# Differential-attention mixers: four projection groups, three weight splits, a key copy and two memsets moved

## The chip, the cores and the metric

One core of a Trainium2 chip runs one program that computes the whole network in a single launch. The metric is the device time of that launch in microseconds (us), lower is better. The kernel before takes 2705.47 us, the median of three runs (2702.37, 2705.47, 2709.46).

The engines are named as the profile names them: PE (matrix multiply, with its weight loads as PEld), DVE (VectorE), ACT (ScalarE), POOL (GpSimd), and SP, whose queue issues the weight DMAs.

## The reference, cut to what matters

A sequence of 512 tokens of width 1024 passes one first block and then four layers. Each layer is a mixer and a gated feed-forward net; the mixers are diff, stick, window, diff. The change touches only the two diff mixers (layers 0 and 3):

```python
def diff_attention(h, w_qkv, lam, subln, rel_bias, lambda_init):
    q, k, v = jnp.split(h @ w_qkv, [qk_w, 2 * qk_w], axis=-1)
    # 8 heads, each with two queries and two keys of 64, and one value of 128
    ...
    s = jnp.einsum('bqhjd,bkhjd->bhjqk', qb, k) * scale + bias
    s = jnp.where(dist >= 0, s, NEG)
    p = jax.nn.softmax(s, axis=-1)
    a = p[:, :, 0] - lam_full * p[:, :, 1]
    return jnp.einsum('bhqk,bkhe->bqhe', a, v)
...
o = rmsnorm(o, subln) * (1.0 - lambda_init)
```

All of it is float32.

## The kernel before

**Three passes.** A float32 product is made of three matmuls of rounded operands. Every weight piece (128 x 2048 numbers, one DMA of 1024 KB) is split: ACT writes the high half whi (`split_hi`, L1297), then POOL writes the low half wlo in four pieces of 512 columns (L1246), in the order of the weight pieces and each as soon as ACT's half is there. PE waits for a piece's wlo before it touches the piece (`wait_piece`, L500; in `project` at L930). Three buffers rotate, so the DMA of a piece is issued when the piece three before it is used up.

**A diff mixer** has 12 weight pieces: for each pair of heads two pieces that give queries and keys (`qk`) and one that gives values (`v`). Its head is called tile t, 0 to 7. For each tile PE computes scores of four query blocks i = 0 to 3, each for two softmaxes (`stacked_pair`: L1003 with the keys' high half k_hi, L1004 with their low half k_lo), turns the normed weights by transposes (`turn`, L1008), multiplies by the values (`pv`, L1047) and sums squares (`squares`).

**Work between.** PE never computes these alone: the projections of later heads are cut into groups (three matmuls of 512 columns for queries and keys, six of 256 for values; a group is one step of `project`), and `Work.fill` puts groups between the scores. `STARTS["diff"]` (L167) says how many groups are done before tile t's scores begin: 26 for tile 0. Two groups stand after each pair of score blocks; after the last, groups up to two short of the next start, then `turn(t)`, which waits block by block for the normed weights. Groups 0 to 15 are piece 0, 16 to 31 piece 1 (into the bank `turn`), 32 to 47 the value piece 2. Before group 32 PE waits for piece 2's wlo and transposes r (`turn_r`, L585).

**DVE** takes finished projections from PSUM (`take_diff`: q_d and k_d at L2190, v at L2184), computes low halves of queries (L2225) and keys (k_lo, L2232), takes the scores (L2256), and after ACT's exponentials makes reciprocals (L2277, L2279), scales the second softmax (L2283, four blocks) and combines both (the norm, L2289, four blocks). It copies the product from PSUM (od, L2269). In every tile but the last it takes the next tile's keys, `take_diff(3t + 3)`, between scaling and norm.

**ACT** computes high halves of queries (L1560) and keys (k_hi, L1566, L1568), the exponentials (L1553), copies of turned weights, and the weight splits. Where a split stands is written by hand: `HI_AT["diff"]` (L175) maps a piece of the mixer to (tile, place); place 0 is a tile's beginning, 1 follows the exponentials and every even tile's queries, 2 stands ahead of the keys. Piece 2 is split right after tile 0's keys.

```python
for i in range(TT):
    stacked_pair(b, t, i, CAUSAL_W[i])
    work.fill(2)
```

Of the kernel before, what the change touches and what calls it, by code (L numbers as in the profile page):

```python
# [146 lines left out]
def some_after(table, unit, first=0):  # L147
# [16 lines left out]

SUMS_AHEAD = 2

STARTS = {"diff": (26, 48, 72, 94, 118, 141, 166, 185), "stick": (24, 46, 68, 91, 115, 139, 163, 181),  # L167
          "window": (30, 44, 60, 68, 76, 84, 92, 100)}

K_UNIT = [6 * (t // 2) + 2 * (t % 2) + 1 for t in range(TILES)]  # L170
# [1 line left out]
WINDOW_Q_UNIT = [2, 3] + [t + 4 for t in range(2, TILES)]  # L172
WINDOW_V_UNIT = 5

HI_AT = {"diff": {3: (0, 1), 4: (1, 0), 5: (1, 2), 6: (2, 1), 7: (3, 0), 8: (3, 2), 9: (4, 1), 10: (5, 0),  # L175
                  11: (5, 2), 12: (6, 1), 13: (7, 0), 14: (8, 0)}}
HI_AT["stick"] = {**HI_AT["diff"], 14: (8, 1)}
HI_AT["window"] = {4: (0, 1), 5: (1, 2), 6: (4, 0), 7: (6, 0), 8: (7, 2)}


# [102 lines left out]
def half_of(j):  # L283

    return slice(64 * j, 64 * j + 64)
# [1003 lines left out]
def scalar_program(act, m, d, st, plan, n_pieces, out):  # L1289
# [280 lines left out]
    def mix_diff(b, layer):  # L1570
        scale = 1.0 - lambda_init(layer)
        queries_high(b, 0)
        act.wait_ge(m["bias_stored"], 32)
        load_bias(0)
        load_bias(1)
        keys_high(b, 0)
        split_hi(b, 2)
        for t in range(TILES + 2):
            hi_at(b, "diff", t, 0)
            if 1 <= t < TILES + 1:  # L1580
                act.wait_ge(m["turned"], b.at("turned", t))
                if t >= 3:
                    act.wait_ge(m["pv_done"], b.at("pv_done", t - 2))
                act.activation(m.aT[(t - 1) % 2][:], m.turn[:, 0:PACKED], ACT.Copy).then_inc(m["at_ready"], 1)
            if 2 <= t:
                h = t - 2
                act.wait_ge(m["on_ready"], b.at("on_ready", h + 1))
                act.activation(m.oh[:, h, :], m.od[h % 3][:], ACT.Copy, scale=scale).then_inc(m["oh_ready"], 1)
            if t < TILES:
                for i in range(TT):  # L1590
                    tile_exps(b, t, i, lambda j: m.e[t % 2][j], CAUSAL_W, BLOCK_OFF)
                if t + 2 < TILES:
                    load_bias(t + 2)
            if t % 2 == 0 and t + 1 < TILES:
                queries_high(b, t + 1)
            hi_at(b, "diff", t, 1)
            if 1 <= t < TILES + 1:
                h = t - 1
                act.wait_ge(m["o_taken"], b.at("o_taken", h + 1))
                if h >= 2:  # L1600
                    act.wait_ge(m["osum_done"], b.at("osum_done", h - 1))
                act.activation(m.sq[:, h % 2, :], m.od[h % 3][:], ACT.Square).then_inc(m["osq_ready"], 1)
            if t % 2 and t + 1 < TILES:
                queries_high(b, t + 1)
            hi_at(b, "diff", t, 2)
            if t + 1 < TILES:
                keys_high(b, t + 1)
            if 1 <= t < TILES + 1:
                h = t - 1
                act.wait_ge(m["ov_ready"], b.at("ov_ready", h + 1))  # L1610
                act.activation(m.ov[h % 2][:], m.ov[h % 2][:], ACT.Ln).then_inc(m["oln_ready"], 1)
                act.wait_ge(m["oln_ready"], b.at("oln_ready", h + 1))
                act.activation(m.ov[h % 2][:], m.ov[h % 2][:], ACT.Exp, scale=-0.5).then_inc(m["ors_ready"], 1)
# [168 lines left out]
def vector_program(dve, m, st, plan):  # L1782
# [13 lines left out]
    def chain(ins):  # L1796
        own.done(ins)
        own.settle()
# [429 lines left out]
    def keys_low(b, t):  # L2228

        for j in range(2):  # L2230
            dve.wait_ge(m["k_high"], b.at("k_high", 4 * t + 1 + j))
            dve.tensor_tensor(m.k_lo[j][half_of(j), :], m.k_d[half_of(j), :],  # L2232
                              m.k_hi[half_of(j), j, :].bitcast(F32), ALU.subtract).then_inc(m["k_low"], 1)

    def mix_diff(b, layer):
        slot = MIXER[:layer].count("diff")
        scale = 1.0 - lambda_init(layer)

        def block(t, j, i):
            return m.e[t % 2][j][:, BLOCK_OFF[i]:BLOCK_OFF[i] + CAUSAL_W[i]]  # L2240
        for j in range(2):
            chain(dve.memset(m.k_lo[j][half_of(1 - j), :].bitcast(F32), 0.0))
        take_diff(b, 0)
        take_diff(b, 1)
        queries_low(b, 0)
        keys_low(b, 0)
        for t in range(TILES + 2):
            if t < TILES:
                dve.wait_ge(m[f"toep{t % 2}"], 16 * (4 * slot + t // 2 + 1))
                if t >= 2:  # L2250
                    dve.wait_ge(m["turned"], b.at("turned", t - 1))
                for i in range(TT):
                    for j in range(2):
                        u, n = 8 * t + 2 * i + j, CAUSAL_W[i]
                        dve.wait_ge(m["su_ready"], b.at("su_ready", u + 1))
                        dve.tensor_tensor_reduce(block(t, j, i), m.ring[2 + j][:, 0:n],  # L2256
                                                 m.toep[t % 2][:, j, 3 * P - P * i:S], 1.0, 3e38, ALU.add, ALU.min,
                                                 m.nmax[:, t % 2, j, i:i + 1]).then_inc(m["su_taken"], 1)
                if t == TILES - 1:
                    take_diff(b, 3 * t + 1)  # L2260
                take_diff(b, 3 * t + 2)
                if t % 2 == 0 and t + 1 < TILES:
                    queries_low(b, t + 1)
            if 1 <= t < TILES + 1:
                h = t - 1
                dve.wait_ge(m["pv_done"], b.at("pv_done", h + 1))
                if h >= 3:
                    dve.wait_ge(m["ol_ready"], b.at("ol_ready", h - 2))
                dve.tensor_copy(m.od[h % 3][:], m.out[:]).then_inc(m["o_taken"], 1)  # L2269
            if 2 <= t:  # L2270
                h = t - 2
                dve.wait_ge(m["oh_ready"], b.at("oh_ready", h + 1))
                dve.scalar_tensor_tensor(m.ol[:, h, :], m.od[h % 3][:], scale, m.oh[:, h, :].bitcast(F32), ALU.mult,
                                         ALU.subtract).then_inc(m["ol_ready"], 1)
            if t < TILES:
                dve.wait_ge(m["exped"], b.at("exped", 8 * t + 8))
                dve.reciprocal(m.rl[:, t % 2, :, :], m.lsum[:, t % 2, :, :]).then_inc(m["rl_ready"], 1)  # L2277
                dve.wait_ge(m["rl_ready"], b.at("rl_ready", t + 1))
                dve.tensor_scalar(m.c1[:], m.rl[:, t % 2, 1, :], m.neg_lam[:, slot:slot + 1], None,  # L2279
                                  ALU.mult).then_inc(m["c1_ready"], 1)  # L2280
                dve.wait_ge(m["c1_ready"], b.at("c1_ready", t + 1))
                for i in range(TT):
                    dve.tensor_scalar(block(t, 1, i), block(t, 1, i), m.c1[:, i:i + 1], None,  # L2283
                                      ALU.mult).then_inc(m["e1_scaled"], 1)
                if t < TILES - 1:
                    take_diff(b, 3 * t + 3)
                for i in range(TT):
                    dve.wait_ge(m["e1_scaled"], b.at("e1_scaled", TT * t + i + 1))
                    dve.scalar_tensor_tensor(block(t, 0, i), block(t, 0, i), m.rl[:, t % 2, 0, i:i + 1],  # L2289
                                             block(t, 1, i), ALU.mult, ALU.add).then_inc(m["normed"], 1)  # L2290
                if t % 2 and t + 1 < TILES:
                    queries_low(b, t + 1)
                    take_diff(b, 3 * t + 4)
                if t + 1 < TILES:
                    keys_low(b, t + 1)
            if 1 <= t < TILES + 1:
                h = t - 1
                dve.wait_ge(m["osum_done"], b.at("osum_done", h + 1))
                if h >= 2:
                    dve.wait_ge(m["on_ready"], b.at("on_ready", h - 1))  # L2300
                dve.tensor_scalar(m.ov[h % 2][:], m.out[:], 1.0 / P, EPS, ALU.mult,
                                  ALU.add).then_inc(m["ov_ready"], 1)
                dve.wait_ge(m["ors_ready"], b.at("ors_ready", h + 1))
                dve.scalar_tensor_tensor(m.od[h % 3][:], m.od[h % 3][:], m.cols[:, C_SUBLN + slot:C_SUBLN + slot + 1],
                                         m.ov[h % 2][:], ALU.mult, ALU.mult).then_inc(m["on_ready"], 1)
            if t % 2 == 0 and t < TILES - 2:
                take_diff(b, 3 * t + 4)
# [224 lines left out]
    for name in plan:  # L2532
        b = st[name]
        layer = int(name[-1]) if name[-1].isdigit() else None
        if name == "first":
            first(b)
        elif name.startswith("norm") and name != "norm_last":
            norm(b)
        elif name in FIRST:
            FIRST[name](b)  # L2540
# [217 lines left out]
```

## Time and profile before

| What | Value |
|---|---|
| median of three runs | 2705.47 us |
| the profiled execution: its own time, its span | 2709.8 us, 2708.0 us |
| PE busy, share of the span | 2647.9 us, 98% |
| DVE, ACT, POOL busy | 1491.3, 1181.2, 1163.0 us |
| mean granted PE clock | 0.994 |
| chain that ended last: PE, DVE, ACT, POOL | 87%, 7%, 3%, 1% |

The busy share of PE is modelled from pipelined matmuls, so a share near the whole span says that PE is the engine that paces the program, and that a wait of PE shows as idle time in the timeline. The two diff mixers lie at about 372 to 622 us and 2100 to 2353 us of the span.

### The profile page before, as it was taken

How to read it: one execution, taken by the hardware profiler on the slowest of the kernel's cores; microseconds unless marked ns; L12 is line 12 of the kernel's file. 1: busy time of each engine (PE TensorE's matmuls, PEld its weight loads, DVE VectorE, ACT ScalarE, POOL GpSimd, SP SyncE). 2: the span in 40 equal slices, each digit the busy share in tenths (PEclk: the TensorE clock that was granted, in tenths of full speed). 3: DMA queues.
4: the chain of work that ended last, by engine and by line, in shares of the span. 5: the costliest groups of instructions: out<-in, count | busy, mean ns of one | idle time of the engine just before them, and what ended most of it. 6: DMA issues, size and time to landing. Idle time of an engine off the chain costs nothing.

```text
span 2708.0 us, 32367 instructions
## 1 busy us (share of the span) xinstructions
PE 2647.9 (98%) x12935; PEld 2153.5 (80%) x12935; DVE 1491.3 (55%) x2683; ACT 1181.2 (44%) x1617; POOL 1163.0 (43%) x880
## 2 busy tenths in 40 slices
PE   8999999999999999999999999999999999999998
PEld 7787677878888877778888876888888787788887
DVE  5888566657554145657554146575522676575522
ACT  4544545643333236653333236433332555443332
POOL 3454433335445532334445541354455333354453
PEclk9999999999999999999999999999999999999999
DMA  4224032222223221112223331222233222222232
GB/s 163 78 93 171 1 117 86 81 76 93 96 106 109 97 95 63 63 65 100 100 94 109 109 109 47 78 102 101 94 109 109 94 86 70 94 94 93 94 120 83
DMA packets 46598, 253.45 MB, mean 94 GB/s; under 512 B 4528, under 2 KB 11200, under 8 KB 18928
## 3 DMA queue, kind: packets, MB, share of 16 engines
q1 hardware_dynamic: 35376, 231.92, 24.5%
q10 hardware_dynamic: 11072, 19.47, 2.2%
q8 instruction: 102, 1.67, 0.2%
q14 instruction: 48, 0.39, 0.0%
HBM read 249.21 MB, written 10.55 MB: 96 GB/s over the span
## 4 chain that ended last, share of the span: by engine, by line
PE 87%; DVE 7%; ACT 3%; POOL 1%; issue 1%; DMA 1%; ACTq 0%; SPq 0%; DVEq 0%
PE ring L493 75%; PE turn L1008 2%; PE ring L990 2%; DVE e L2283 1%; POOL wlo L1246 1%; PE ring L788 1%; PE turn L493 1%; PE out L1047 1%; PE ring L657 1%; PE ring L1003 1%; PE out L804 1%; PE ring L1004 1%; DVE sp L2326 1%; DVE k_lo L2232 1%; DVE e L2256 1%
## 5 line engine op out<-in xcount | busy, mean ns | idle before, releaser
L1246 POOL TENSOR_TENSOR wlo<-raw,whi 128x512 fp32r<-128x512 f32 x840 | 1117.8, 1362 | 1474.9 <-ACT whi L1297 1474.9
L493 PE MATMUL ring<-xh,whi 128*128 128x512 f32 x1888 | 749.5, 397 | 9.1 <-DVE xl L1802 8.2
L493 PE MATMUL ring<-xl,whi 128*128 128x512 f32 x1888 | 736.1, 390 | 0.0
L493 PE MATMUL ring<-xh,wlo 128*128 128x512 f32 x1888 | 736.0, 390 | 0.0
L1297 ACT ACTIVATE whi<-raw 128x2048 fp32r<-128x2048 f32 x215 | 411.6, 1915 | 421.7 <-DMA raw<-in_pieces 407.1
L493 PEld LDWEIGHTS ring<-xh,whi 128*128 128x128 f32 x1888 | 354.9, 188 | 97.4 <-issue 23.9
L493 PEld LDWEIGHTS ring<-xh,wlo 128*128 128x128 f32 x1888 | 354.7, 188 | 74.7
L493 PEld LDWEIGHTS ring<-xl,whi 128*128 128x128 f32 x1888 | 355.1, 188 | 72.5 <-issue 3.4
L2479 DVE SCALAR_TENSOR_TENSOR taps<-u,conv,taps 128x511 f32<-128x511 f32 (+1 forms) x344 | 294.3, 901 | 18.1 <-ACT taps L1744 15.6
L2493 DVE TENSOR_TENSOR u<-ring,r 128x512 f32<-128x512 f32 x168 | 114.4, 687 | 300.7 <-PE ring L493 300.7
L1744 ACT ACTIVATE taps<-u,conv 128x512 f32<-128x512 f32 x172 | 137.9, 808 | 307.4 <-DVE u L2493 307.4
L493 PE MATMUL ring<-hh,whi 128*128 128x512 f32 (+1 forms) x693 | 265.3, 383 | 0.0
L493 PE MATMUL ring<-hl,whi 128*128 128x512 f32 (+1 forms) x693 | 265.1, 383 | 0.0
L493 PE MATMUL ring<-hh,wlo 128*128 128x512 f32 (+1 forms) x693 | 265.1, 383 | 0.0
L2467 DVE TENSOR_TENSOR h<-ring,h 128x512 f32<-128x512 f32 x64 | 44.1, 689 | 320.1 <-PE ring L873 277.3
L493 PE MATMUL ring<-whi,xh 128*128 128x256 f32 (+1 forms) x576 | 181.1, 314 | 7.0 <-DVE k_d L2190 4.9
L493 PE MATMUL ring<-wlo,xh 128*128 128x256 f32 (+1 forms) x576 | 174.2, 302 | 0.0
L493 PE MATMUL ring<-whi,xl 128*128 128x256 f32 (+1 forms) x576 | 174.0, 302 | 0.0
L493 PEld LDWEIGHTS ring<-hh,whi 128*128 128x128 f32 x693 | 130.2, 188 | 25.5
L493 PEld LDWEIGHTS ring<-hl,whi 128*128 128x128 f32 x693 | 130.2, 188 | 25.4
L493 PEld LDWEIGHTS ring<-hh,wlo 128*128 128x128 f32 x693 | 130.2, 188 | 25.4
L1747 ACT ACTIVATE taps<-taps 128x512 f32<-128x512 f32 x88 | 55.7, 633 | 171.5 <-DVE taps L2479 171.5
(318 smaller groups left out, 3588.6 us busy)
## 6 DMA issues: line engine op xcount, KB each, us to landing
raw<-in_pieces SPq DMA_DIRECT2D x215, 1024.0 KB, 4.7
toep<-diag_store ACTq DMA_DIRECT2D x16, 512.0 KB, 3.6
diag_store<-diag_row ACTq DMA_DIRECT2D x1, 5120.0 KB, 25.0
band_store<-band_row ACTq DMA_DIRECT2D x1, 3072.0 KB, 32.4
h<-in_x SPq DMA_DIRECT2D x4, 512.0 KB, 7.3
wbias<-band_store ACTq DMA_DIRECT2D x4, 512.0 KB, 7.1
raw<-in_pieces SPq DMA_DIRECT2D x4, 256.0 KB, 7.4
result<-h SPq DMA_DIRECT2D x2, 512.0 KB, 3.0
```

What stands on the lines that cost most here:

```text
L493: ins = pe.matmul(out, stationary, moving, start=first and n == 0, stop=last and n == 2)
L657: ins = pe.matmul(out, x[:, tok], weights[slot][:, w], start=begins, stop=ends)
L788: pe.matmul(bank(("score", p, j, i))[:, 0:n], q[:, i * P:(i + 1) * P], k[:, 0:n], start=True, stop=True).then_inc(m["unit_ready"], 1)
L990: pe.matmul(m.ring[2 + j][:, 0:n], qs[part, i * P:(i + 1) * P], ks[part, lo:lo + n], start=True, stop=True).then_inc(m["su_ready"], 1)
L1008: ins = pe.transpose(m.turn[:, to:to + P], src[:, at:at + P], m.ident[:])
L1246: ins = pool.tensor_tensor(m.wlo[slot][:, part], m.raw[slot][:, part], m.whi[slot][:, part].bitcast(F32), ALU.subtract)
L1297: act.activation(m.whi[p % SLOTS][:], m.raw[p % SLOTS][:], ACT.Copy).then_inc(m["hi_done"], 1)
L1744: act.activation(taps[g][:], m.u[g][:], ACT.Identity, scale=cols[:, 4 * g + 2:4 * g + 3], bias=cols[:, 4 * g + 3:4 * g + 4]).then_inc(m["t ...
L1747: act.activation(taps[0][0:rows, :], taps[0][0:rows, :], ACT.Silu).then_inc(m["silu"], 1)
L2467: dve.tensor_tensor(m.h[:, k, :], ring(b, k)[:], m.h[:, k, :], ALU.add).then_inc(m["unit_taken"], 1)
L2479: dve.scalar_tensor_tensor(y[:, shift:S], m.u[g][:, 0:S - shift], cols[:, tap:tap + 1], y[:, shift:S], ALU.mult, ALU.add).then_inc(m[signa ...
L2493: dve.tensor_tensor(m.u[g][:], ring(b, 2 * t + g)[:], m.r[:], ALU.mult).then_inc(m["unit_taken"], 1)
```

## The change

The number of groups ahead of tile 0's scores goes from 26 to 30, in both diff mixers. Weight pieces 6, 9 and 12 are split at a new place 3, ahead of the exponentials of tiles 2, 4 and 6, where they stood behind them. DVE takes the next tile's keys, in even tiles, right after the next tile's low query halves, ahead of the copy of the product; odd tiles keep the old place. The two memsets that clear the unused halves of k_lo stand ahead of the norm that precedes the mixer. The other mixers keep their tables. The diff, cut to its lines:

```diff
-STARTS = {"diff": (26, 48, 72, 94, 118, 141, 166, 185), ...
+STARTS = {"diff": (30, 48, 72, 94, 118, 141, 166, 185), ...
-HI_AT = {"diff": {..., 6: (2, 1), ..., 9: (4, 1), ..., 12: (6, 1), ...}}
+HI_AT = {"diff": {..., 6: (2, 3), ..., 9: (4, 3), ..., 12: (6, 3), ...}}
+HI_AT["stick"] = {**HI_AT["diff"], 6: (2, 1), 9: (4, 1), 12: (6, 1), 14: (8, 1)}
 # ACT, mix_diff
                 act.activation(m.oh[:, h, :], ...
+            hi_at(b, "diff", t, 3)
             if t < TILES:
                 for i in range(TT):
                     tile_exps(...)
 # DVE, mix_diff
-        for j in range(2):
-            chain(dve.memset(m.k_lo[j][half_of(1 - j), :].bitcast(F32), 0.0))
         take_diff(b, 0)
...
                 if t % 2 == 0 and t + 1 < TILES:
                     queries_low(b, t + 1)
+                    take_diff(b, 3 * t + 3)
...
-                if t < TILES - 1:
+                if t % 2 and t < TILES - 1:
                     take_diff(b, 3 * t + 3)
 # DVE, the list of stages
         elif name.startswith("norm") and name != "norm_last":
+            if name.startswith("norm_a") and MIXER[layer] == "diff":
+                clear_halves()
             norm(b)
```

On PE, in tile 0 of the first mixer, this is what stands after the second score block (whi_57 is piece 1, whi_55 is piece 2). Before:

```order
L1003 MATMUL ring<-k_hi,q_s 128x256
L1004 MATMUL ring<-k_lo_193,q_s 128x256
L493 MATMUL turn<-xh,whi_57 128x512
L493 MATMUL turn<-xl,whi_57 128x512
L493 MATMUL turn<-xh,wlo_60 128x512
```

With the change:

```order
L1003 MATMUL ring<-k_hi,q_s 128x256
L1004 MATMUL ring<-k_lo_193,q_s 128x256
L585 MATMUL out<-ident,r 128x128 x4
L493 MATMUL ring<-whi_55,xh 128x256
L493 MATMUL ring<-wlo_58,xh 128x256
L493 MATMUL ring<-whi_55,xl 128x256
```

Piece 2 now begins between the second and the third score block, where it began after the fourth; the four groups of piece 1 stand ahead of the first block instead.

On DVE, in tile 0, from the low query halves to the norm. Before:

```order
L2225 TENSOR_TENSOR q_s<-q_d,q_s 64x512 x2
L2277 RECIPROCAL rl<-lsum 128x8
L2279 TENSOR_SCALAR c_126<-rl,neg_lam 128x4
L2283 TENSOR_SCALAR e_185<-e_185,c_126 128x128
L2283 TENSOR_SCALAR e_185<-e_185,c_126 128x256
L2283 TENSOR_SCALAR e_185<-e_185,c_126 128x384
L2283 TENSOR_SCALAR e_185<-e_185,c_126 128x512
L2190 SCALAR_TENSOR_TENSOR k_d<-turn,r 128x512
L2289 SCALAR_TENSOR_TENSOR e_186<-e_186,rl,e_185 128x128
```

With the change:

```order
L2226 TENSOR_TENSOR q_s<-q_d,q_s 64x512 x2
L2191 SCALAR_TENSOR_TENSOR k_d<-turn,r 128x512
L2282 RECIPROCAL rl<-lsum 128x8
L2284 TENSOR_SCALAR c_126<-rl,neg_lam 128x4
L2288 TENSOR_SCALAR e_185<-e_185,c_126 128x128
L2288 TENSOR_SCALAR e_185<-e_185,c_126 128x256
L2288 TENSOR_SCALAR e_185<-e_185,c_126 128x384
L2288 TENSOR_SCALAR e_185<-e_185,c_126 128x512
L2294 SCALAR_TENSOR_TENSOR e_186<-e_186,rl,e_185 128x128
```

The copy of the keys (k_d) moves ahead of reciprocal and scaling; in tiles 2, 4 and 6 it also moves ahead of od (L2269) and ol (L2273).

On ACT, at the beginning of tile 2 (oh is the last step of place 0). Before:

```order
L1584 ACTIVATE aT_195<-turn 128x1280
L1588 ACTIVATE oh<-od_200 128x512
L1553 ACTIVATE e_186,lsum<-e_186,nmax 128x128
L1553 ACTIVATE e_185,lsum<-e_185,nmax 128x128
L1553 ACTIVATE e_186,lsum<-e_186,nmax 128x256
```

With the change:

```order
L1584 ACTIVATE aT_195<-turn 128x1280
L1588 ACTIVATE oh<-od_200 128x512
L1297 ACTIVATE whi_56<-raw_53 128x2048
L1553 ACTIVATE e_186,lsum<-e_186,nmax 128x128
L1553 ACTIVATE e_185,lsum<-e_185,nmax 128x128
```

The split of piece 6 (whi_56) stands ahead of the eight exponentials that it followed.

## Rows read from the trace of the kernel before

**Rows 1.** The page, part 1: busy us, share of the span, instructions.

```profile
PE 2647.9 (98%) x12935; PEld 2153.5 (80%) x12935; DVE 1491.3 (55%) x2683; ACT 1181.2 (44%) x1617; POOL 1163.0 (43%) x880
```

**Rows 2.** Waits of PE, whole run: engine and line, releaser, total us, times, longest.

```profile
PE ring L1003 <- DVE k_lo L2232: 6.4, 2, 3.2
```

**Rows 3.** Timeline of PE, first mixer, tile 0: start, us, engine, line, operation, [idle before].

```profile
379.44 0.39 PE L493 MATMUL turn<-xh,wlo 128*128 128x512 f32 x1
383.02 0.30 PE L1003 MATMUL ring<-k_hi,q_s 128*128 128x128 f32 x1 [3.20 <-DVE k_lo L2232]
...
390.44 0.40 PE L1003 MATMUL ring<-k_hi,q_s 128*128 128x512 f32 x1
...
391.36 0.60 PE L585 MATMUL out<-ident,r 128*128 128x128 f32 x4
```

**Rows 4.** Stretches: length, busy us of five engines (instructions), granted clock, DMA share, GB/s.

```profile
383.60:386.90 3.30, 3.30 (x11) 2.72 (x11) 0.66 (x5) 1.61 (x5) 2.38 (x2) 0.50 0.02 5
...
2110.80:2117.40 6.60, 5.75 (x18) 4.91 (x19) 2.05 (x9) 4.08 (x10) 4.26 (x4) 0.50 0.10 38
```

**Rows 5.** Timeline of DVE, first mixer, tile 0.

```profile
376.71 0.48 DVE L2242 MEMSET k_lo<- 64x512 f32 x1 [0.17 <-DVE r L1861]
...
377.88 0.69 DVE L2190 SCALAR_TENSOR_TENSOR q_d<-ring,r 128x512 f32<-128x512 f32 x1
...
381.36 1.40 DVE L2232 TENSOR_TENSOR k_lo<-k_d,k_hi 64x512 fp32r<-64x512 f32 x2
...
392.33 0.69 DVE L2190 SCALAR_TENSOR_TENSOR q_d<-turn,r 128x512 f32<-128x512 f32 x1
...
396.50 5.53 DVE L2283 TENSOR_SCALAR e<-e,c 128x128 f32<-128x128 f32 x4
...
402.56 1.93 DVE L2289 SCALAR_TENSOR_TENSOR e<-e,rl,e 128x128 f32<-128x128 f32 x4
```

**Rows 6.** Timelines of ACT and POOL, first mixer, tile 0.

```profile
382.53 1.91 ACT L1297 ACTIVATE whi<-raw 128x2048 fp32r<-128x2048 f32 x1
...
402.67 1.28 ACT L1566 ACTIVATE k_hi<-k_d 64x512 fp32r<-64x512 f32 x2 [6.20 <-DVE k_d L2190]
...
405.29 1.92 ACT L1297 ACTIVATE whi<-raw 128x2048 fp32r<-128x2048 f32 x1
...
384.52 5.01 POOL L1246 TENSOR_TENSOR wlo<-raw,whi 128x512 fp32r<-128x512 f32 x4 [22.03 <-ACT whi L1297]
396.55 5.21 POOL L1246 TENSOR_TENSOR wlo<-raw,whi 128x512 fp32r<-128x512 f32 x4 [7.02 <-ACT whi L1297]
```

**Rows 7.** Timeline of PE, first mixer, tile 0's turn and tile 1's first score.

```profile
403.05 2.15 PE L1008 MATMUL turn<-ident,e 128*128 128x128 f32 x10 [1.03 <-DVE e L2289]
...
406.47 0.22 PE L1003 MATMUL ring<-k_hi,q_s 128*128 128x128 f32 x1
```

**Rows 8.** Timeline of DVE, first mixer, tile 1's keys.

```profile
425.23 3.33 DVE L2232 TENSOR_TENSOR k_lo<-k_d,k_hi 64x512 fp32r<-64x512 f32 x2 [0.70 <-ACT k_hi L1566]
```

**Rows 9.** Timeline of PE, second mixer: the same two ends of tile 0.

```profile
2108.06 0.39 PE L493 MATMUL turn<-xh,wlo 128*128 128x512 f32 x1
...
2137.59 0.31 PE L1003 MATMUL ring<-k_hi,q_s 128*128 128x128 f32 x1
```

**Rows 10.** Timeline of PE, first mixer: waits in tiles 2, 4 and 6.

```profile
449.08 0.39 PE L493 MATMUL ring<-whi,xh 128*128 128x256 f32 x1 [1.90 <-DVE k_d L2190]
...
497.53 0.39 PE L493 MATMUL ring<-whi,xh 128*128 128x256 f32 x1 [0.53 <-DVE k_d L2190]
...
547.13 0.30 PE L1008 MATMUL turn<-ident,e 128*128 128x128 f32 x1 [1.60 <-DVE e L2289]
...
552.99 0.39 PE L1003 MATMUL ring<-k_hi,q_s 128*128 128x256 f32 x1 [0.39 <-DVE nmax L2256]
```

**Rows 11.** Timeline of DVE, first mixer: the scaling in tiles 1 and 2.

```profile
418.55 1.28 DVE L2283 TENSOR_SCALAR e<-e,c 128x128 f32<-128x128 f32 x4
...
445.14 3.29 DVE L2283 TENSOR_SCALAR e<-e,c 128x128 f32<-128x128 f32 x4
```

More of the change, by code:

```diff
@@ L165 @@
 SUMS_AHEAD = 2
-STARTS = {"diff": (26, 48, 72, 94, 118, 141, 166, 185), "stick": (24, 46, 68, 91, 115, 139, 163, 181),
+STARTS = {"diff": (30, 48, 72, 94, 118, 141, 166, 185), "stick": (24, 46, 68, 91, 115, 139, 163, 181),
           "window": (30, 44, 60, 68, 76, 84, 92, 100)}
@@ L173 @@
 WINDOW_V_UNIT = 5
-HI_AT = {"diff": {3: (0, 1), 4: (1, 0), 5: (1, 2), 6: (2, 1), 7: (3, 0), 8: (3, 2), 9: (4, 1), 10: (5, 0),
-                  11: (5, 2), 12: (6, 1), 13: (7, 0), 14: (8, 0)}}
-HI_AT["stick"] = {**HI_AT["diff"], 14: (8, 1)}
+HI_AT = {"diff": {3: (0, 1), 4: (1, 0), 5: (1, 2), 6: (2, 3), 7: (3, 0), 8: (3, 2), 9: (4, 3), 10: (5, 0),
+                  11: (5, 2), 12: (6, 3), 13: (7, 0), 14: (8, 0)}}
+HI_AT["stick"] = {**HI_AT["diff"], 6: (2, 1), 9: (4, 1), 12: (6, 1), 14: (8, 1)}
 HI_AT["window"] = {4: (0, 1), 5: (1, 2), 6: (4, 0), 7: (6, 0), 8: (7, 2)}
@@ L2233, in keys_low, with clear_halves @@
                               m.k_hi[half_of(j), j, :].bitcast(F32), ALU.subtract).then_inc(m["k_low"], 1)
+    def clear_halves():
+        for j in range(2):
+            chain(dve.memset(m.k_lo[j][half_of(1 - j), :].bitcast(F32), 0.0))
     def mix_diff(b, layer):
```

## The prediction

> **What bounds the kernel now.** I read the page first: PE is busy for 98% of the span [rows 1], so a step of another engine costs time only where PE waits for it. The list of PE's waits then shows where: the longest single wait in the diff mixers is the one for the first tile's low keys, 3.2 us, once in each of the two mixers [rows 2]. The timeline shows what stands on both sides of it. PE has done its 26 groups at 379.44 and sits idle for 3.20 us until 383.02, because k_lo comes late [rows 3]. The view of stretches adds a second price: right after that wait the granted clock is 0.50, the lower of PE's two levels (1.2 GHz), for 3.3 us in the first mixer and 6.6 us in the second [rows 4]. Half of what PE works in such a stretch is lost: 1.65 us of 3.30 busy, 2.9 us of 5.75 busy. What PE did before the fall was to wait.
>
> The change attacks this wait and the smaller ones of tiles 2, 4 and 6. I take tile 0 first, at full clock, then the clock, then the even tiles.
>
> **Memsets.** In the mixer they stand from 376.71 to the first q_d at 377.88 [rows 5]. They move to where DVE waits for PE's sum of squares, so there they cost nothing; if DVE were busy there, they would cost the 1.17 us that they cost now. In the mixer q_d, k_d, the high halves on ACT, k_lo and the split of piece 2 behind them all come 1.17 us earlier.
>
> **Four groups ahead of tile 0.** PE gets 12 matmuls more in front of the scores. One of 512 columns takes 0.23 (four from 390.44 to 391.36 [rows 3]), so PE is done at 379.44 + 13 x 0.23 = 382.43. The low keys end at 381.36 + 1.40 - 1.17 = 381.59 [rows 5], so the wait of 3.20 is gone. But every later group also comes four places sooner. PE does the first score block (0.5, half of 0.92), two groups (1.38), the second block (0.5), and stands at piece 2 at 384.8, with two score blocks still behind that wait in its queue. Piece 2's low half is POOL's from 384.52 for 5.01 us [rows 6], and starts when ACT has split it (382.53, behind k_hi); with 1.17 gained it ends at 388.36. So a new wait of 3.55 us takes the place of the old one. After it PE does turn_r (0.35 estimated from its row of four short matmuls), two groups of the value piece, the third block, two groups, the fourth block: 0.35 + 1.44 + 0.7 + 1.44 + 0.92 = 4.85 (256 columns at half of 0.23), to 393.2 where it now stands at 391.36. **DVE gets the last scores 1.85 us later**, so its next step starts at 394.18, not 392.33 [rows 5].
>
> **Keys taken earlier in tile 0.** Counted from that step, scaling starts at +4.17 and POOL's piece 3 at +4.22 [rows 5, 6]; the four scalings take 5.53 us, one for each of POOL's four sub-pieces, because DVE gets one step in per sub-piece. Taking k_d first costs DVE 0.6 there and saves 0.6 behind the scaling: nothing by itself. But ACT's k_hi waits 6.20 us for k_d now (402.67), and the split of piece 4 stands behind k_hi (405.29) [rows 6]. With k_d at about +3.6 the two k_hi steps (2.6 together) and the split (1.92) are done at about +8.9, before POOL ends piece 3 at +9.43. So POOL runs on into piece 4, to +4.22 + 2 x 5.21 = +14.64, where it now pauses for the norm. In front of PE's turn stand now DVE's c1, four scalings and four norms, beside eight sub-pieces: one step each, the last norm alone behind them, 0.5 (a quarter of 1.93 [rows 5]): +15.1. Now the norms end at 404.49, which is +12.16, and PE starts tile 1's scores at 406.47 [rows 7], 1.98 after. So those scores start at 394.18 + 15.1 + 1.98 = 411.3. The norm beside POOL is in no row. The nearest is k_lo, also with two operands from SBUF: 3.33 beside POOL [rows 8] and 1.40 without [rows 5]. The two ends are blocked like the scaling, or not at all (1.93 for all four, which gives 3.0 less); I take blocked, by k_lo.
>
> The Trainium skill (SBUF — State Buffer, section "Who interferes with whom") states that a VectorE instruction with two SBUF inputs contends with a GpSimd instruction that reads SBUF, and that the loser is blocked for the whole instruction. By that rule the norms are blocked too and this step of the change works against itself; the k_lo rows agree with it, and no run here shows it for the norm.
>
> **Sum of tile 0 at full clock.** First mixer: 411.3 - 406.47 = +4.8. Second mixer: it now goes from 2108.06 to 2137.59 [rows 9], 29.53, where the first needs 406.47 - 379.44 = 27.03, since it has more low clock; the same new path of 31.86 gives +2.3 there. Together **+7.1**. The low clock of before is inside these times.
>
> **Clock.** The new path has two waits per mixer: 3.55 for piece 2, and some 5 for the first normed block. Waits of 3.2 were followed by low clock both times [rows 4]. I price each of the four at 1.65, the shorter stretch: **+6.6**. Ends: nothing, if the clock stays, and 2.9 each (11.6), the longer stretch.
>
> **Even tiles.** PE waits 1.90, 0.53, 1.60 and 0.39 us in tiles 2, 4, 6 and at tile 7's first scores [rows 10], each time for DVE, which is late because its scaling runs beside POOL: 3.29 in tile 2 against 1.28 in tile 1 [rows 11]. Splitting the piece ahead of the exponentials lets POOL finish before the scaling starts, and k_d no longer stands behind the scaling, so all four waits go. The split delays the exponentials by 1.9, but they wait for DVE's maxima for about as long, so nothing of it reaches DVE's reciprocal. In tiles 4 and 6 k_d may wait some 0.6 for PE's last groups and hold up od behind it; the sum of squares on PE comes later than that, so I take nothing. From start to start (recorded ends overlap the next start) the four waits are 5.1, and tile 6's transposes, fed one by one like tile 0's [rows 7], 0.75 more: 5.8 per mixer, **-11.6** for both. Odd tiles keep their order and their small waits.
>
> **Sum:** 7.1 + 6.6 - 11.6 = +2.1 us. The profiled execution took 2709.8 (span 2708.0 and 1.8 around it) and lies 4.3 above the median, at the top of the three runs; the sum is a difference, so I set it on the median: 2705.5 + 2.1 = **2707.6**. About 0.3% (8.1 us) is what a measurement of this kernel can tell from no change.
>
> **Rivals.**
> - *Slower: the low clock lasts through both new waits.* For it: in the second mixer the clock was low for 6.6 us and PE had come back to full work within it [rows 4]. Price: all 4.85 of work after the first wait at half clock, and 2.9 after the second, 7.75 per mixer, 15.5: 7.1 + 15.5 - 11.6 = +11, 2716.5. It decides from 12.6 us of clock loss, 3.1 per wait. Against it: the first mixer's stretch ended after 3.3. Chance 0.20.
> - *The norms are not held up by POOL* (piece 4 comes later, or the norm is not blocked). 2 x 3.0 less: -3.9, 2701.6. Against it: k_lo's rows. Chance 0.13, no change by the measure.
> - *Faster: the same, and the clock stays up.* -3.9 - 6.6 = -10.5, 2695. For it: the waits of 1.90 and 1.60 cost no clock. Chance 0.13.
> - *The change does not do what it says*: a split at its new place could stand waiting for its weights. Their DMA is issued a tile earlier, when the piece three before is used up, so I give it no chance of its own.
>
> My forecast, no change, keeps 0.54. No change in all: 0.54 + 0.13 = 0.67; faster 0.13; slower 0.20. The range goes from 2699, below the second rival, to 2717, the first: it leaves out the third rival and little else.
>
> **What would show it.** Right: in tile 0 PE has no wait for k_lo but one of 3 to 4 us for wlo ahead of turn_r; POOL's pieces 3 and 4 run back to back, and the four norms of tile 0 take about 5 us, not 1.93; granted clock 0.50 after both waits; scaling of tile 2 near 1.3 and PE's waits of tiles 2, 4 and 6 gone. Wrong: tile 0 as short as before (then the wait for piece 2 was mis-timed), or waits of even tiles that stay, with another releaser.

## The result, and the profile after

| | before | after |
|---|---|---|
| median of 18 runs, us (lowest to highest) | 2705.08 (2700.69 to 2710.04) | 2709.61 (2704.62 to 2713.69) |
| ratio after / before, 95% interval | | 1.0017 [1.001, 1.0024] |
| the profiled execution: its time, its span | 2709.8, 2708.0 | 2711.8, 2710.0 |
| mean granted PE clock in it | 0.994 | 0.991 |

The change costs 4.6 us (2.7 to 6.5): real, and within the 0.3%. The prediction was 2707.6 (2699 to 2717), +2.1, no change that a measurement can tell. The two profiled executions differ by 2.0; that of before lies 4.7 above its median, that of after 2.2 above its own.

In PE's list of waits after the change, both entries of the keys (k_lo [rows 2] and k_d [rows 10]) are gone. The one for the normed weights (e) has grown, and one for a weight piece in tile 0 is new (us in total, times, longest; the first line is that of before):

```profile
PE turn L1008 <- DVE e L2289: 5.2, 4, 1.6
...
PE turn L1008 <- DVE e L2294: 15.3, 6, 5.9
...
PE out L585 <- POOL wlo L1246: 7.1, 2, 3.6
```

PE's timeline of tile 0 in the first mixer, which answers to [rows 3, 7], shows where they stand. The first row is the last matmul of the 26th group, the last one tile 1's first score:

```profile
378.49 0.39 PE L493 MATMUL turn<-xh,wlo 128*128 128x512 f32 x1
...
381.44 0.22 PE L1003 MATMUL ring<-k_hi,q_s 128*128 128x128 f32 x1
...
387.52 0.66 PE L585 MATMUL out<-ident,r 128*128 128x128 f32 x4 [3.64 <-POOL wlo L1246]
...
407.29 0.45 PE L1008 MATMUL turn<-ident,e 128*128 128x128 f32 x1 [5.92 <-DVE e L2294]
408.60 0.69 PE L1008 MATMUL turn<-ident,e 128*128 128x128 f32 x2 [0.87 <-DVE e L2294]
410.14 1.78 PE L1008 MATMUL turn<-ident,e 128*128 128x128 f32 x7 [0.85 <-DVE e L2294]
...
414.27 0.31 PE L1003 MATMUL ring<-k_hi,q_s 128*128 128x128 f32 x1
```

The first score no longer waits. Two score blocks later PE stands 3.64 us before piece 2, and 5.92 us before the turn. From the first row to the last it is 35.78 us, where it was 27.03: +8.75. In the second mixer the same two ends are these, 35.64 apart where [rows 9] has 29.53, so +6.1:

```profile
2110.41 0.39 PE L493 MATMUL turn<-xh,wlo 128*128 128x512 f32 x1
...
2146.05 0.31 PE L1003 MATMUL ring<-k_hi,q_s 128*128 128x128 f32 x1
```

DVE and POOL in the first mixer show why the turn comes late. These rows answer to [rows 5, 6]:

```profile
395.00 0.69 DVE L2191 SCALAR_TENSOR_TENSOR q_d<-turn,r 128x512 f32<-128x512 f32 x1
...
398.67 0.69 DVE L2191 SCALAR_TENSOR_TENSOR k_d<-turn,r 128x512 f32<-128x512 f32 x1
399.51 1.04 DVE L2284 TENSOR_SCALAR c<-rl,neg_lam 128x4 f32<-128x4 f32 x1
400.58 5.30 DVE L2288 TENSOR_SCALAR e<-e,c 128x128 f32<-128x128 f32 x4
405.80 4.95 DVE L2294 SCALAR_TENSOR_TENSOR e<-e,rl,e 128x128 f32<-128x128 f32 x4
```

```profile
399.22 10.45 POOL L1246 TENSOR_TENSOR wlo<-raw,whi 128x512 fp32r<-128x512 f32 x8 [11.75 <-ACT whi L1297]
```

POOL's row has eight sub-pieces, pieces 3 and 4 without a pause (before: four, a pause, four). The scaling and then the norms run beside them one step per sub-piece, and the four norms take 4.95 where they took 1.93.

The even tiles went the other way. In tile 2 the keys are taken ahead of the scaling, which takes 1.27 where [rows 11] had 3.29, since POOL is done by then (the two rows below). The waits of [rows 10] are gone. Of PE's waits for DVE in tiles 2, 4 and 6 only such are left as before has too, 0.3 for v and, in tile 6, 0.63 for DVE's maxima (0.65 before).

```profile
450.13 0.69 DVE L2191 SCALAR_TENSOR_TENSOR k_d<-ring,r 128x512 f32<-128x512 f32 x1
452.43 1.27 DVE L2288 TENSOR_SCALAR e<-e,c 128x128 f32<-128x128 f32 x4
```

Last, the clock, by stretches (length, busy us of five engines, granted clock, DMA share, GB/s), to set beside [rows 4]:

```profile
388.79:392.20 3.41, 3.41 (x16) 3.41 (x16) 1.13 (x4) 0.75 (x3) 0.00 (x0) 0.50 0.00 0
...
401.40:405.86 4.46, 0.00 (x0) 0.00 (x0) 4.46 (x5) 2.50 (x2) 4.46 (x5) 1.00 0.00 0
405.86:416.10 10.24, 7.09 (x29) 6.08 (x30) 7.68 (x13) 1.87 (x4) 3.81 (x3) 0.50 0.07 12
2119.35:2122.76 3.41, 3.41 (x17) 3.41 (x18) 0.00 (x0) 0.00 (x0) 0.00 (x0) 0.50 0.05 14
2136.41:2146.65 10.24, 5.87 (x26) 5.05 (x26) 8.26 (x9) 1.24 (x1) 5.04 (x4) 0.50 0.00 0
```

Each of the four new waits has a stretch at half clock. The second kind begins while PE still stands idle (PE works 0.00 us from 401.40 on) and outlasts the turn.

### The profile page after: what moved, and what is told of

The parts are those of the page before. It is cut to its first block, busy times and chain, and to the rows that moved or that the text cites. A ratio compares the mean times of both kernels' runs of the same rounds, so it can differ in the third digit from the quotient of the medians.

```text
span 2710.0 us, 32369 instructions
## 1 busy us (share of the span) xinstructions
PE 2647.1 (98%) x12935; PEld 2156.0 (80%) x12935; DVE 1476.8 (54%) x2683; ACT 1179.9 (44%) x1617; POOL 1161.7 (43%) x880
## 4 chain that ended last, share of the span: by engine, by line
PE 90%; DVE 5%; ACT 3%; POOL 2%; issue 1%; DMA 1%; ACTq 0%; SPq 0%; DVEq 0%
PE ring L493 77%; PE turn L1008 2%; PE ring L990 2%; POOL wlo L1246 2%; PE out L1047 1%; PE ring L788 1%; PE ring L657 1%; PE out L804 1%; PE ring L1003 1%; PE ring L1004 1%; DVE sp L2331 1%; PE out L1053 1%; ACT whi L1297 0%; PE turn L493 0%; DVE e L2288 0%
## 5 line engine op out<-in xcount | busy, mean ns | idle before, releaser
L2484 DVE SCALAR_TENSOR_TENSOR taps<-u,conv,taps 128x511 f32<-128x511 f32 (+1 forms) x344 | 294.6, 902 | 17.4 <-ACT taps L1745 14.6
L493 PEld LDWEIGHTS ring<-hl,whi 128*128 128x128 f32 x693 | 130.2, 188 | 25.5
## 6 DMA issues: line engine op xcount, KB each, us to landing
band_store<-band_row ACTq DMA_DIRECT2D x1, 3072.0 KB, 32.4
```

The costliest lines, as they stand in the source:

```text
L493: ins = pe.matmul(out, stationary, moving, start=first and n == 0, stop=last and n == 2)
L2484: dve.scalar_tensor_tensor(y[:, shift:S], m.u[g][:, 0:S - shift], cols[:, tap:tap + 1], y[:, shift:S], ALU.mult, ALU.add).then_inc(m[signa ...
```

## The experiments

Executions of one kernel differ by several us, and much of that lies outside the diff mixers: PE reaches the 26th group of the first mixer anywhere from 374.3 to 379.6 us in the fourteen profiled executions. So beside the median and its ratio I read two lengths from each trace: **tile 0**, from the last matmul of the 26th group to tile 1's first score (as above), and **the rest**, from there to the first score of tile 7's third block. Both are given for the first and the second mixer. Each ratio is to executions of before that were measured beside the run (medians 2705.48, 2705.65 and 2705.84 for e1 to e4, e5 to e8 and e9 to e12), and it isn't the ratio of two medians, so the two readings of one run can differ by 1 to 2 us.

| kernel | median us | ratio to before [95%] | tile 0 | the rest |
|---|---|---|---|---|
| before | 2705.08 | | 27.0, 29.5 | 148.5, 148.8 |
| the change | 2709.61 | 1.0017 [1.001, 1.0024] | 35.8, 35.6 | 142.9, 142.3 |
| e1: even tiles alone | 2692.74 | 0.9952 [0.9939, 0.9964] | 27.0, 25.5 | 142.1, 142.1 |
| e2: 30 groups alone | 2720.46 | 1.0054 [1.0042, 1.0066] | 32.4, 33.5 | 150.0, 148.5 |
| e3: tile 0's keys alone | 2716.86 | 1.0041 [1.0029, 1.0053] | 31.8, 33.2 | 150.5, 148.5 |
| e4: memsets alone | 2703.87 | 0.9992 [0.9982, 1.0002] | 24.3, 23.5 | 148.5, 150.0 |
| e5: change, tile 0's keys late | 2702.53 | 0.9984 [0.9976, 0.9993] | 32.2, 32.1 | 142.0, 142.0 |
| e6: change, piece 4 late | 2701.08 | 0.9986 [0.9977, 0.9995] | 30.1, 30.1 | 142.6, 142.5 |
| e7: change, piece 2 early | 2699.83 | 0.9979 [0.9971, 0.9988] | 30.4, 30.0 | 142.7, 142.0 |
| e8: change, pieces 2 and 3 early | 2679.84 | 0.9905 [0.9893, 0.9918] | 21.0, 21.0 | 142.1, 142.0 |
| e9: e8 with 26 groups | 2683.72 | 0.9924 [0.991, 0.9938] | 23.7, 22.2 | 142.0, 142.1 |
| e10: e8, tile 0's keys late | 2681.71 | 0.9915 [0.99, 0.9929] | 21.0, 21.0 | 142.0, 142.0 |
| e11: change with 28 groups | 2699.64 | 0.9983 [0.9973, 0.9992] | 31.6, 31.8 | 142.0, 142.0 |
| e12: e8 with 29 groups | 2679.42 | 0.9908 [0.9893, 0.9924] | 20.6, 20.5 | 142.0, 142.0 |

**The parts one at a time.**

e1 keeps the even tiles' part alone: it has 26 groups, the memsets at their old place, and tile 0's keys behind the scaling, so that behind `queries_low` only tiles 2, 4 and 6 take keys (against the changed kernel, cut to this step):

```diff
-    take_diff(b, 3 * t + 3)
+    if t > 0:
+        take_diff(b, 3 * t + 3)
```

> The kernel before with the even tiles' part alone: pieces 6, 9 and 12 split ahead of the exponentials and the next tile's keys taken early in tiles 2, 4 and 6; tile 0, its 26 groups and the memsets stay. My theory: the even tiles' part stands by itself and gives what the trace of the change shows between tile 1 and tile 7, 6.2 us per mixer: -12.4, about 2693. PE's waits of 1.90, 0.53, 1.60 and 0.39 go, those of tile 0 (3.20 and 1.03) stay. Rival: the gain hangs on tile 0, whose two weight pieces now run back to back on POOL and so put POOL ahead for the rest of the mixer; then less than half of it comes, -6 or less, and waits stay in tile 2.

Measured -13 us (0.9952), and the rest is 6.5 and 6.7 us shorter in the two mixers while tile 0 of the first stays at 27.0. The first theory holds. Of PE's waits for DVE in the diff mixers these are left, the first two in tile 0, beside short ones for v and ol (at most 0.3 each), which before has too:

```profile
PE ring L1003 <- DVE k_lo L2233: 6.4, 2, 3.2
PE turn L1008 <- DVE e L2296: 2.1, 2, 1.0
PE ring L1003 <- DVE nmax L2261: 1.3, 2, 0.6
```

e2 changes `STARTS["diff"][0]` from 26 to 30 in the kernel before, and nothing else.

> The kernel before with 30 groups for 26 ahead of tile 0 alone. My theory: the wait for k_lo falls from 3.20 to about 0.6 (PE is done at 382.4, k_lo at 382.8), but PE then stands before piece 2 at 385.4, whose low half POOL ends at 389.5: a wait of about 4.1, with 4.85 of work behind it and up to 1.7 of low clock. The last scores come some 4.7 later (396), and the norms with them, at the same distance as before (12.2 behind DVE's next step). So +4.7 in the first mixer and about +2.2 in the second, and up to 2.5 of low clock behind the turn in each: +7 to +12. Rival: the loss in tile 0 is the early keys' alone; then the groups only change places with the wait, and the time is that of before, within 2 us, or less.

Measured +14.6 us (11.4 to 17.9), above the range that I gave; tile 0 and the rest of both mixers are 10.4 us longer in its trace. The mechanism is there: the wait for k_lo is 0.48, and a longer one for piece 2 takes its place, though no key was taken early and no memset moved.

```profile
383.22 0.30 PE L1003 MATMUL ring<-k_hi,q_s 128*128 128x128 f32 x1 [0.48 <-DVE k_lo L2232]
...
389.73 0.66 PE L585 MATMUL out<-ident,r 128*128 128x128 f32 x4 [3.95 <-POOL wlo L1246]
...
407.86 2.61 PE L1008 MATMUL turn<-ident,e 128*128 128x128 f32 x10 [4.27 <-DVE e L2289]
```

e3 takes tile 0's keys early in the kernel before, and changes nothing else:

```diff
     queries_low(b, t + 1)
+    if t == 0:
+        take_diff(b, 3)
...
-if t < TILES - 1:
+if 0 < t < TILES - 1:
     take_diff(b, 3 * t + 3)
```

> The kernel before with the early keys in tile 0 alone (taken right behind the low query halves; 26 groups, old splits, old memsets). My theory: k_hi and the split of piece 4 behind it come earlier, POOL runs pieces 3 and 4 back to back, and each norm takes about one sub-piece of POOL: the four norms take 4.9 instead of 1.93 and PE's turn comes 3 us later. So +6 for both mixers, up to +11 if the longer wait ahead of the turn is followed by low clock. Rival: moving k_d ahead of the scaling costs nothing, since it only changes places with it: 0, within 1 us.

Measured +11.1 us (7.8 to 14.3), at the upper end. POOL runs through, the norms take 4.95, and PE waits three times at the turn, where its one long wait was 1.03:

```profile
401.19 0.30 PE L1008 MATMUL turn<-ident,e 128*128 128x128 f32 x1 [2.67 <-DVE e L2291]
402.50 0.44 PE L1008 MATMUL turn<-ident,e 128*128 128x128 f32 x2 [1.01 <-DVE e L2291]
404.04 1.78 PE L1008 MATMUL turn<-ident,e 128*128 128x128 f32 x7 [1.10 <-DVE e L2291]
```

```profile
399.69 4.95 DVE L2291 SCALAR_TENSOR_TENSOR e<-e,rl,e 128x128 f32<-128x128 f32 x4
```

So either edit of tile 0 does harm without the other.

e4 moves the two memsets of the kernel before ahead of the norm, and nothing else.

> The kernel before with the two memsets moved ahead of the norm, nothing else. My theory: q_d, k_d and k_lo come 1.17 earlier, PE's wait for k_lo falls from 3.20 to 2.03, and all of tile 0 with it, since its end hangs on the chain from these scores: -1.2 per mixer, -2.3 in all; if the shorter wait is not followed by low clock, 1.65 and 2.9 more, -6.9. Rival: the chain ahead of the scores is set by another step (the square sum, the load of the bias), and nothing changes.

The ratio leaves 0.5 us slower to 4.9 faster. The trace shows the shift: the wait for k_lo is 1.97 in both mixers, not 3.20, and no low clock follows it. But the profiled execution is one of the two fastest of the twelve (2697.31, at a mean granted clock of 0.998, where six are at 0.994), so it doesn't speak for the others' clock. The interval holds the -2.3, leaves out the -6.9, and can't tell -2.3 from nothing.

**The change with one part taken back or moved.**

e5 is the change with e1's edit on tile 0's keys alone (30 groups and memsets stay).

> The changed kernel with tile 0's keys back at the old place, behind the scaling (all else as changed). My theory: k_hi and with it the split of piece 4 come later, POOL pauses between pieces 3 and 4, the four norms take about 1.9 instead of 4.94, and the wait of 5.9 ahead of the turn falls to about 3: -3 per mixer, and up to 2.5 less of low clock: 6 to 11 below the changed kernel, 0 to 6 below the kernel before. Rival: the turn waits because the last scores come late, not for the norms' length; then nothing changes against the changed kernel.

Measured 4.3 below before by the ratio, 7.1 below the change by the medians, and tile 0 is 3.6 and 3.5 us shorter. The norms take 1.92, the wait at the turn 4.26. It stays above the 3 that I expected because turn_r and four groups of piece 2 that PE did between the last scores and the turn now stand ahead of the last scores: 0.35 and four times 0.72, 3.2 us, which with the 1.03 of before [rows 7] make 4.3. e2, with the same 30 groups and norms of 1.92, has 4.27.

e6 leaves DVE's order alone and moves only the split of piece 4, on ACT and with it on POOL (the stick mixer keeps its table):

```diff
-HI_AT["diff"] = {3: (0, 1), 4: (1, 0), ...
+HI_AT["diff"] = {3: (0, 1), 4: (1, 3), ...
```

> The changed kernel with piece 4 split later, behind the copy of tile 0's turned weights and ahead of tile 1's exponentials; the keys of tile 1 are still taken early. This takes POOL from beside the norms and leaves DVE's order as it is. My theory: the norms are held up by POOL alone, so they take about 1.9 instead of 4.94, and the time falls by 6 to 11 against the changed kernel, as far as PE does not come to wait for piece 4 in tile 1 (it needs it some 14 us behind tile 1's first score, POOL would be done some 9 behind it). Rival: the norms are slow for another reason than POOL, as their order behind the early keys; then they still take 4.9 and the time is the same.

Tile 0 is 5.7 and 5.6 us shorter, the median 8.5 below the change. With POOL done at 400.10 the norms that begin at 400.64 take 1.93, though the keys are as early as in the change:

```profile
396.43 4.28 DVE L2288 TENSOR_SCALAR e<-e,c 128x128 f32<-128x128 f32 x4
400.64 1.93 DVE L2294 SCALAR_TENSOR_TENSOR e<-e,rl,e 128x128 f32<-128x128 f32 x4
```

```profile
395.08 5.02 POOL L1246 TENSOR_TENSOR wlo<-raw,whi 128x512 fp32r<-128x512 f32 x4 [10.22 <-ACT whi L1297]
```

The rival falls: it is POOL that holds the norms up, and the early keys cost only by calling it. ACT's half of the split, which e6 moves too, isn't the cause: in the change it ends before the norms begin at 405.80, and ACT then stands idle for 8.03 us, to 411.95:

```profile
402.01 1.91 ACT L1297 ACTIVATE whi<-raw 128x2048 fp32r<-128x2048 f32 x1
```

e7 takes the other wait away by splitting piece 2 where ACT idles:

```diff
 # ACT, the list of stages
 elif name.startswith("norm") and name != "norm_last":
+    if name.startswith("norm_a") and MIXER[layer] == "diff":
+        split_hi(st[f"mix{layer}"], 2)
     norm(b)
...
     keys_high(b, 0)
-    split_hi(b, 2)
```

> The changed kernel with piece 2 split on ACT ahead of the norm before the mixer, where ACT is idle for 9.9 us and the piece has landed, instead of behind tile 0's keys. My theory: POOL has the low half long before PE comes to it; the wait of 3.64 goes, and the low clock behind it (1.7), so that the last scores of tile 0 come 5.4 earlier and all behind them keeps its distance: 10.8 below the changed kernel, about 6 below the kernel before; the wait of 5.9 ahead of the turn stays. Rival: the wait only moves: with the last scores earlier the turn waits as much longer for the norms, because POOL and not the scores sets when they run; then under 2 us come of it.

Tile 0 is 5.4 and 5.7 us shorter (5.4 expected), the median 9.8 below the change. The wait at the turn is the same to the digit, so the wait for piece 2 was worth its full length and the clock behind it:

```profile
401.29 0.45 PE L1008 MATMUL turn<-ident,e 128*128 128x128 f32 x1 [5.92 <-DVE e L2295]
```

e8 also puts piece 3 ahead of tile 0's exponentials: `3: (0, 1)` becomes `3: (0, 0)` in the diff mixers.

> The same as the run with piece 2 split early, and piece 3 split at the beginning of tile 0, ahead of its exponentials, instead of behind them. My theory: POOL is done with piece 3 before DVE scales, so the four scalings take 1.3 instead of 5.5 and the norms 1.9 instead of 4.9; the turn comes 6.4 earlier than in that run, with 0 to 2.5 less of low clock: 24 to 29 below the changed kernel, 19 to 24 below the kernel before (2681 to 2686). Rival: DVE's steps are slow for another reason than POOL, and the gain stays that of the run with piece 2 alone.

Measured 2679.84, 0.9905, slightly better than expected: 29.8 below the change, 25.7 below before. Tile 0 is 21.0 us in both mixers. POOL does piece 3 ahead of the scaling, and no wait for k_lo, piece 2 or the norms is in PE's list:

```profile
378.72 5.05 POOL L1246 TENSOR_TENSOR wlo<-raw,whi 128x512 fp32r<-128x512 f32 x4 [10.35 <-ACT whi L1297]
```

```profile
390.75 1.27 DVE L2289 TENSOR_SCALAR e<-e,c 128x128 f32<-128x128 f32 x4
391.94 1.93 DVE L2295 SCALAR_TENSOR_TENSOR e<-e,rl,e 128x128 f32<-128x128 f32 x4
```

**What the tile-0 edits are worth once the splits are early.** e9, e10 and e12 are e8 with 26 groups, with tile 0's keys late, and with 29 groups; e11 is the change with 28.

> The kernel with pieces 2 and 3 split early, and 26 groups ahead of tile 0 again for 30. My theory: the 30 groups are right once piece 2 is there in time. With 26 PE is done at 375.1 of that run's trace and k_lo at 376.95: a wait of about 1.9 comes back; the turn's drip (about 0.8) goes, so +1.1 per mixer, and up to 1.7 each if low clock follows the wait: 2 to 5 above the run with 30. Rival: the number of groups does not matter once the splits are early, the time is the same within 1 us.

Measured 3.9 above e8 (5.1 by the ratios), tile 0 longer by 2.7 and 1.2, with the wait of 1.97 for k_lo back. The 30 groups gain 3.9 to 5.1 here, where they cost 14.6 in e2.

> The kernel with pieces 2 and 3 split early, and tile 0's keys back behind the scaling. My theory: the early keys cost only by bringing piece 4 beside the norms; with piece 3 done before the scaling nothing runs on POOL there, k_d only changes places with the scaling, and the time is that of the run with early keys, within 1.5 us. Rival: the early keys cost or gain by themselves, 3 us or more for both mixers.

Tile 0 is the same to 0.01 us. The medians differ by 1.9, a little more than I allowed, within the spread of either. As far as the traces show, the early keys of tile 0 do nothing by themselves.

> The changed kernel with 28 groups ahead of tile 0 for 30. My theory: two groups stand ahead of piece 2 again (PE comes to it behind the third score block), so the wait for its low half falls from 3.64 to about 2.5 and the last scores come 2 us earlier, up to 3.8 if less low clock follows; the norms keep their distance to them: 4 to 8 below the changed kernel. Rival: the end of tile 0 hangs on POOL's own chain (pieces 3 and 4) and not on the last scores; then the turn waits longer instead, and nothing changes.

Tile 0 is 4.1 and 3.9 us shorter than in the change; the wait for piece 2 is 1.79 and 1.92, not 2.5, and no low clock follows it. The median lies 10 below the change, outside the 4 to 8 that I expected; the trace gives 8.

> The kernel with pieces 2 and 3 split early, and 29 groups for 30. My theory: PE comes to the first scores 0.7 earlier, still behind k_lo, and one group more covers the norms: the drip of the turn falls, 1 us per mixer, so 0 to 2 below the run with 30. Rival: the drip stays, since the norms and not the groups set it: the same within 0.5 us.

Tile 0 is 0.4 to 0.5 us shorter in each mixer, by less than I expected; the medians, 2679.42 and 2679.84, don't tell them apart. **e8 and e12 beat both kernels**, that of before by 0.9%, the changed one by 1.1%.

## Why the prediction was right

The sum came out as two large terms of opposite sign, and both were near. That their errors cancel in part is luck: tile 0 came out 1.7 above the forecast at full clock and its clock 0.8 above, the even tiles 1.4 below, so that the sum of the measured terms is +3.2 for the +2.1.

**Tile 0: expected +7.1 at full clock and +6.6 for the clock, 13.7; measured +8.75 and +6.1 in the two mixers, 14.9.** Of this 6.1 is clock (below), so 8.8 answers to the 7.1. The wait for piece 2 was worked out as 3.55 and is 3.64 and 3.48. POOL's two pieces were to end 14.64 behind DVE's q_d; they end at 409.67, 14.67 behind it. The norms were to end at +15.1 and ended at 410.74, +15.74: this is the term that was too small, by 0.6 per mixer and most of the 1.7, since the last norm began 0.33 behind POOL's end and took 0.74 where I had 0.5. The last scores came 3.6 later against the groups, not 1.85; the difference, 1.7, is the low clock behind the first wait, which the sum carries in its own term.

**Clock: 1.65 for each of four waits.** Behind piece 2 it is half of 3.41, 1.7, both times. Behind the turn PE worked at half clock from 411.56 to 416.10 and from 2143.35 to 2146.65, which costs 2.3 and 1.65; up to tile 1's first score it is 1.35 in each. Together 7.4, and 6.1 inside tile 0. Both ends of the range, 0 and 2.9 for a wait, occur behind the same wait, so that the middle was hit is luck too: e6 has two waits of 3.48 with full clock behind them, e5 two of 3.48 with 6.83 us at half clock, of which PE works 5.37 in the first mixer, so 2.7 are lost.

**Even tiles: expected -11.6; measured -13 in e1's time and in the rest of its two mixers.** The four waits went and no new one came; the term was some 1.4 too small. In the change itself the rest is 12.1 shorter, since about 1 us of the turn's low clock falls into it.

**The norm beside POOL** was the unknown that I priced by k_lo (3.33 beside POOL, 1.40 without). e6 settles it: 1.93 without POOL, 4.95 with, in one and the same order of DVE. The rule of the Trainium skill (SBUF — State Buffer, section "Who interferes with whom") that a VectorE instruction with two SBUF inputs contends with a GpSimd instruction that reads SBUF agrees with these two norms. Beside POOL the scaling, which reads one block from SBUF, is held up as well (5.30, and 1.27 without POOL in e8). POOL's own sub-pieces hardly give way: eight take 10.45 beside DVE's scaling and norms, and four 5.05 in e8 beside DVE's scores.

**The rivals.** The slower one (2716.5) needed 12.6 us of clock; it was 7.4. "No hold-up of the norms" is ruled out by e3 and e6. "The clock stays up" did not happen, though e6 shows that it can behind the first wait.

What stays open is 2 us: the medians differ by 4.5, the profiled executions by 2.0, and the two mixers of these by 2.8 (8.75 + 6.1 in tile 0, -5.7 and -6.4 in the rest). One execution is profiled of each, and in which stretch the others of before gained their 4.7 against it isn't recorded. But the gain goes with the clock: of the seventeen executions of before beside e9 to e12, the seven at a mean granted clock of 0.994, like the profiled one, took 2706.95 to 2710.18, the four at 0.997 took 2700.36 to 2702.2. e1's second mixer, with the same tile 0 as before but no low clock, took 25.5 there for 29.5, so such differences do occur in this place. The parts' medians don't add to the whole either (+14.6, +11.1, -2.2 and -13 make +10.5). That e2 came out above its range is of the same kind: its trace holds 10.4 of its 14.6.

## What to carry to other kernels

Work that fills a wait is taken from somewhere: before moving it ahead, look what PE meets next, and whether that is there in time. Here four groups bought off a wait of 3.2 us and ran into one of 3.6 for the next weight piece, and the cure was to prepare that piece in an idle stretch of ACT and POOL, after which the same four groups were a gain. A step that is made earlier also releases what stands behind it: where POOL and DVE share the work, keep POOL's pieces out of the stretch in which DVE's steps with operands from SBUF are what PE waits for.

## What was not expected of the hardware

**Low clock behind a wait is not settled by the wait's length.** In the diff mixers of the fourteen profiled executions, 14 of the 17 idle stretches of PE of 3.2 to 4.0 us had a stretch at 0.50 beside them (3.41 or 6.83 us long), and so had all nine of 4.2 to 5.9 us (3.41 to 10.24), but also four of the fourteen of 1.8 to 2.0. In the second mixer of before, 3.41 us at 0.50 (from 2134.60) stand behind the turn, whose wait was 1.02; they are part of the 29.53 that the prediction put down to more low clock. The same wait differs between the mixers of one execution: behind 3.20, before has 3.41 us in the first and 6.83 in the second, e1 3.41 and none. These are e5's and e6's first mixers. e5's stretch begins 1.46 ahead of the end of its wait of 3.48, e6's row at the end of its own:

```profile
386.77:393.60 6.83, 5.37 (x23) 5.37 (x24) 0.94 (x3) 0.42 (x1) 1.40 (x2) 0.50 0.24 100
```

```profile
384.90:388.50 3.60, 3.59 (x29) 3.59 (x30) 1.05 (x4) 0.51 (x1) 0.00 (x0) 1.00 0.05 18
```
